# Last expert pair on its own: column-wise last weight loads, repeated bias products, and a rearranged final norm

**Profiler page.** One profiled execution on the slowest core, in us unless ns is written; L12 is line 12 of the kernel. 1 busy time (PEld: TensorE's weight loads), 2 busy tenths in 40 slices (PEclk: granted clock), 3 DMA queues, 4 the chain that ended last, 5 costly groups with the idle time before them and its releaser, 6 DMA issues.

```text
span 1160.6 us, 13704 instructions
## 1 busy us (share of the span) xinstructions
PE 1073.8 (93%) x5487; PEld 536.4 (46%) x5487; DVE 365.2 (31%) x561; ACT 200.0 (17%) x283; POOL 113.5 (10%) x81
## 2 busy tenths in 40 slices
PE   6999999899999999989898989989998989898986
PEld 5999987543434343434343434343434343334332
DVE  5998896321212121212121212121212121212122
ACT  4536454301000000000000000000000000000001
POOL 3445557100000000000000000000000000000000
PEclk9999999899999999999999998999999999899989
DMA  9665579789999999999999999999999999999992
GB/s 273 222 215 182 156 298 393 274 313 385 426 430 425 431 426 428 429 427 430 427 430 429 428 429 427 430 427 430 429 427 430 427 430 427 430 428 427 428 424 91
DMA packets 57696, 441.49 MB, mean 380 GB/s; under 512 B 6464, under 2 KB 29116, under 8 KB 31996
## 3 DMA queue, kind: packets, MB, share of 16 engines
q1 hardware_dynamic: 54572, 436.80, 91.3%
q0 software_dynamic: 464, 3.69, 0.8%
q10 hardware_dynamic: 2624, 0.50, 0.3%
HBM read 439.90 MB, written 1.06 MB: 380 GB/s over the span
## 4 chain that ended last, share of the span: by engine, by line
PE 54%; DMA 34%; DVE 6%; issue 3%; ACT 1%; POOL 1%; SPq 1%; DVEq 0%; POOLq 0%; ACTq 0%
PE ps L1591 35%; DMA ring<-in_w_gate_up 33%; PE ps L1576 6%; PE ps L1658 2%; PE ps L1350 1%; DVE wlo L937 1%; PE ps L1343 1%; PE ps L1344 1%; PE ps L1491 1%; PE ps L1495 1%; PE ps L1492 1%; PE ps L1697 1%; PE ps L1652 1%; DVE work L988 1%; DMA ring<-in_w_in 1%
## 5 line engine op out<-in xcount | busy, mean ns | idle before, releaser
L1591 PE MATMUL ps<-ring,work 128*64 128x512 f32 x3040 | 696.6, 610 | 58.0 <-DMA ring<-in_w_gate_up 51.6
L1591 PEld LDWEIGHTS ps<-ring,work 128*64 128x64 f32 x3040 | 225.5, 140 | 502.2 <-issue 485.3
L1248 DVE TENSOR_SCALAR work<-ps 128x512 f32<-128x512 f32 x32 | 22.1, 692 | 435.2 <-PE ps L1591 434.6
L1269 DVE TENSOR_TENSOR work<-work,ps 128x512 f32<-128x512 f32 x64 | 44.0, 688 | 238.3 <-PE ps L1697 238.3
L869 ACT ACTIVATE work<-work 128x512 f32<-128x512 f32 x32 | 20.2, 631 | 538.9 <-DVE work L1248 537.3
L598 POOL TENSOR_SCALAR small<-small 128x1 f32<-128x1 f32 x6 | 2.1, 354 | 904.2 <-ACT work L899 901.5
L1343 PE MATMUL ps<-xg,whi 128*128 128x256 f32 x352 | 87.3, 286 | 0.5 <-ACT whi L711 0.5
L609 POOL TENSOR_TENSOR wlo<-work,whi 128x1024 fp32r<-128x1024 f32 x30 | 79.8, 2661 | 76.2 <-ACT whi L711 76.1
L1344 PE MATMUL ps<-xg,whi 128*128 128x256 f32 x352 | 86.3, 283 | 0.0
L1576 PEld LDWEIGHTS ps<-work 128*128 128x128 f32 x544 | 67.7, 198 | 15.5 <-issue 15.5
L1576 PE MATMUL ps<-work 128*128 128x128 f32 x544 | 72.6, 287 | 0.7 <-DVE work L1222 0.7
(11 more groups left out here) (207 smaller groups left out, 623.4 us busy)
## 6 DMA issues: line engine op xcount, KB each, us to landing
ring<-in_w_gate_up SPq DMA_DIRECT2D x125, 2048.0 KB, 26.8
ring<-in_w_down SPq DMA_DIRECT2D x59, 2048.0 KB, 26.8
work<-in_w_in SPq DMA_DIRECT2D x22, 1024.0 KB, 5.4
ring<-in_w_down SPq DMA_DIRECT2D x10, 1024.0 KB, 8.5
work<-in_w_out SPq DMA_DIRECT2D x8, 1024.0 KB, 5.0
ring<-acum_scratch POOLq DMA_DIRECT2D x1, 2048.0 KB, 7.4
work<-in_w_gate_up SPq DMA_DIRECT2D x1, 2048.0 KB, 16.9
ring<-in_w_gate_up SPq DMA_DIRECT2D x2, 1024.0 KB, 6.7
```

The source lines that it names most:

```text
L1269: ins = dve.tensor_tensor(h[:, t, cols], h[:, t, cols], ps[:, ADD_BANKS[n], :], ALU.add)
L1591: mm = pe.matmul(ps[a * 64:a * 64 + 64, bank, :], lhs[:, a * 64:a * 64 + 64], w[a], start=first, stop=last, skip_group_check=True)
```

**Timings so far.**

- median of 3 runs: 1164.06 us (1161.09 to 1167.45)
- profiled execution, own time: 1162.29 us
- its span: 1160.6 us
- TensorE busy: 1073.8 us (93%)
- VectorE busy: 365.2 us (31%)
- ScalarE busy: 200.0 us (17%)
- GpSimd busy: 113.5 us (10%)
- HBM over the span: 380 GB/s; steady 40ths of the span 424 to 431 GB/s
- first 40th of the span (the mixer's input weights): 273 GB/s
- chain that ended last: TensorE 54%, DMA 34%, VectorE 6%, issue 3%, ScalarE 1%, GpSimd 1%

**Computes.**

```python
for expert e, its tokens xb:
    gu = xb @ w_gate_up[e] + b_gate_up[e]          # (1024 x 2048)
    gate = min(gu[:, :1024], 7); up = clip(gu[:, 1024:], -7, 7)
    hid = (up + 1) * (gate * sigmoid(1.702 * gate))
    out = hid @ w_down[e] + b_down[e]              # (1024 x 1024)
    y[tokens] += out * router_gate
h = h + y
return h * rsqrt(mean(h * h) + 1e-5) * final_norm_w
```

**Change tried.**

- Loads of the last pair: the last two gate/up chunks are loaded gate columns first, then up columns, each half with a semaphore of its own. The last two down chunks, before in halves by rows, come in three parts: columns 0 to 511 of all four row groups, then columns 512 to 1023 of two row groups, then of the other two.
- TensorE in the last pair: waits by those parts; no gather and no bias products for a next pair; the two bias products of down are issued three times over with the same result.
- VectorE: the last two pairs stand outside the loop. The last has no selection or gather for a next pair; its four additions follow each other, then the product with the final norm's weights.
- ScalarE takes the squares by half rows as each addition is done and scales the first 128 tokens; VectorE scales the other 128 in one operation with the weights. GpSimd adds the two half sums first. Each output tile has its own semaphore.

```diff
-                for c in range(RING + 1, 2 * CHUNKS - 2):
+                for c in range(RING + 1, 2 * CHUNKS - 6):
                     sp.wait_ge(chunk_done, done + (t * 2 * CHUNKS + c - RING + 1))
                     load_chunk(t * 2, c)
 
                 for half in range(2):
+                    for c in range(2 * CHUNKS - 6, 2 * CHUNKS - 4):
+                        slot = (c - 1) % RING
+                        sp.wait_ge(chunk_done, done + (t * 2 * CHUNKS + c - RING + 1))
+                        src = w_gate_up[PAIRS * 2 - 2 + c % 2, 768:1024, :].rearrange("(p k) n -> p k n", p=P)
+                        cols = slice(half * 1024, half * 1024 + 1024)
+                        sp.dma_start(ring[:, slot, :].rearrange("p (k n) -> p k n", k=2)[:, :, cols], src[:, :, cols])\
+                            .then_inc(ring_full[slot] if half else last_upper, 16)
+                for c in range(2 * CHUNKS - 4, 2 * CHUNKS - 2):
+                    sp.wait_ge(chunk_done, done + (t * 2 * CHUNKS + c - RING + 1))
+                    load_chunk(t * 2, c)
+
+                for part_, (rows_, cols) in enumerate(((slice(0, 4), slice(0, 512)), (slice(0, 2), slice(512, 1024)),
+                                                       (slice(2, 4), slice(512, 1024)))):
                     for c in range(2 * CHUNKS - 2, 2 * CHUNKS):
                         slot = (c - 1) % RING
                         sp.wait_ge(chunk_done, done + (t * 2 * CHUNKS + c - RING + 1))
-                        src = w_down[PAIRS * 2 - 2 + c % 2, 512:1024, :].rearrange("(p k) n -> p (k n)", p=P)
-                        sp.dma_start(ring[:, slot, half * 2048:half * 2048 + 2048],
-                                     src[:, half * 2048:half * 2048 + 2048])\
-                            .then_inc(ring_full[slot] if half else last_half, 16)
+                        src = w_down[PAIRS * 2 - 2 + c % 2, 512:1024, :].rearrange("(p k) n -> p k n", p=P)
+                        sp.dma_start(ring[:, slot, :].rearrange("p (k n) -> p k n", k=4)[:, rows_, cols],
+                                     src[:, rows_, cols])\
+                            .then_inc((last_left, last_middle, ring_full[slot])[part_], 16)
...
+            final = Chain(pool, pool_final)
+
+            def final_root(rnd):
+
+                final.turn(rnd, 4)
+                for t in range(TT):
+                    r = rstd[:, t:t + 1]
+                    pool.wait_ge(last_sq, rnd * 4 + (3 + t))
+                    final.step(pool.tensor_tensor(r, sumsq2[:, 2 * t:2 * t + 1], sumsq2[:, 2 * t + 1:2 * t + 2],
+                                                  ALU.add))
+                    final.step(pool.tensor_scalar(r, r, 1.0 / D, EPS, ALU.mult, ALU.add))
+                    pool.tensor_tensor(r, r, power[:, 0:1], ALU.pow).then_inc(last_rstd, 1)
...
-                    item(rnd * PAIRS + p, rnd * (PAIRS + 1) + p)
+                    item(rnd * PAIRS + p, rnd * PAIRS + p)
+                for n in range(4):
+                    half, t = divmod(n, 2)
+                    act.wait_ge(moe_added, rnd * 4 + (n + 1))
+                    act.activation(squares[n], h[:, t, half * 512:half * 512 + 512], ACT.Square,
+                                   accum_out=sumsq2[:, 2 * t + half:2 * t + half + 1]).then_inc(last_sq, 1)
+                act.wait_ge(last_rstd, rnd * 2 + 1)
+                act.wait_ge(weighted_ready, rnd + 1)
+                act.activation(weighted[0], weighted[0], ACT.Copy, scale=rstd[:, 0:1]).then_inc(out_ready[0], 1)
...
+            def add_last(i, rnd):
+
+                def add(n):
+                    half, t = divmod(n, 2)
+                    cols = slice(half * 512, half * 512 + 512)
+                    dve.wait_ge(add_ps, i * 4 + (n + 1))
+                    dve.tensor_tensor(h[:, t, cols], h[:, t, cols], ps[:, ADD_BANKS[n], :], ALU.add)\
+                        .then_inc(moe_added, 1)
+
+                def weigh(n):
+                    half, t = divmod(n, 2)
+                    cols = slice(half * 512, half * 512 + 512)
+                    dve.wait_ge(moe_added, rnd * 4 + (n + 1))
+                    moe.step(dve.tensor_tensor(weighted[t][:, cols], h[:, t, cols], final_row[:, cols], ALU.mult))
+
+                dve.wait_ge(final_row_loaded, 16)
+                for n in range(4):
+                    add(n)
+                weigh(0)
+                dve.wait_ge(moe_added, rnd * 4 + 3)
+                dve.tensor_tensor(weighted[0][:, 512:1024], h[:, 0, 512:1024], final_row[:, 512:1024], ALU.mult)\
+                    .then_inc(weighted_ready, 1)
+                dve.wait_ge(last_rstd, rnd * 2 + 2)
+                dve.scalar_tensor_tensor(out=weighted[1], in0=h[:, 1, :], scalar=rstd[:, 1:2],
+                                         in1=final_row, op0=ALU.mult, op1=ALU.mult).then_inc(out_ready[1], 1)
+
+            def item(i, g, p, u, rnd, last=False):
+                moe.base, moe.n = rnd * (PAIRS * ITEM_STEPS - 2) + p * ITEM_STEPS, 0
+                if not last:
+                    build_sel(g + 1, p + 1, rnd)
...
+                if last:
+                    add_last(i, rnd)
+                    assert moe.n == ITEM_STEPS - 2
+                    return
...
-                with dve.Fori(0, PAIRS // 2) as t:
+                with dve.Fori(0, PAIRS // 2 - 1) as t:
                     for u in range(2):
                         p = t * 2 + u
                         item(rnd * PAIRS + p, g + p, p, u, rnd)
+                for u in range(2):
+                    p = PAIRS - 2 + u
+                    item(rnd * PAIRS + p, g + p, p, u, rnd, last=(u == 1))
...
-            sent(dve.memset(cnt[:, 3:4], 0.0), moe_added, 1)
-
-            dve.wait_ge(final_row_loaded, 16)
-            for t in range(TT):
-                dve.tensor_tensor(weighted[t], h[:, t, :], final_row, ALU.mult).then_inc(weighted_ready, 1)
-            for t in range(TT):
-                dve.wait_ge(weighted_ready, t + 1)
-                dve.wait_ge(last_rstd, t + 1)
-                dve.tensor_scalar(weighted[t], weighted[t], rstd[:, t:t + 1], None, ALU.mult)\
-                    .then_inc(out_ready, 1)
...
-                    w = [s if s is None else s.rearrange("p (k n) -> p k n", k=2) for s in chunk_pair(step)]
+                    if last_of is not None and step == 3:
+                        pe.wait_ge(last_upper, last_of * 32 + 32)
+                        w = [ring[:, (u * CHUNKS + 2 * step + a - 1) % RING, :] for a in range(2)]
+                    else:
+                        w = chunk_pair(step)
+                    w = [s if s is None else s.rearrange("p (k n) -> p k n", k=2) for s in w]
 
                     if step != 2:
                         pe.wait_ge(xsel_ready, g * 3 + STEP_PARTS[step])
 
+                    last_step = last_of is not None and step == 3
                     upper_first = cold and step < 2
                     for n, kk in ([(n, kk) for kk in range(2) for n in range(4)] if upper_first else
                                   [(n, kk) for n in range(4) for kk in range(2)]):
                         k = 2 * step + kk
+                        if last_step and (n, kk) == (2, 0):
+                            chunk_pair(step)
                         for mm in halves(n, xsel[u][:, k, :], [gate_up_cols(v, kk, n) for v in w],
                                          False, k == KD - 1):
                             if kk == 1 and n == 3:
@@ -1645,10 +1717,13 @@
                     if cold and step < 2:
                         gather(g, step + 1)
 
-                gather(g + 1, 0)
-                gather(g + 1, 1)
-
-                for n in range(2):
+                if last_of is None:
+                    gather(g + 1, 0)
+                    gather(g + 1, 1)
+                else:
+                    pe.wait_ge(selg_ready, i + 1)
+
+                for n in (0, 1) if last_of is None else (0, 1) * 3:
                     pe.matmul(ps[:, 6 + n, :], sele[0:2 * E, :], bdn_parts[0:2 * E, n * 512:n * 512 + 512], start=True,
                               stop=False, skip_group_check=True)
 
@@ -1657,7 +1732,8 @@
                     for f in range(4):
                         mm = pe.transpose(ps[:, n, f * P:f * P + P], hid[:, pick(512 * n + f, P, 4)], ident[:, :])
                     mm.then_inc(hidT_ps, 1)
-                gather(g + 1, 2)
+                if last_of is None:
+                    gather(g + 1, 2)
                 pe.wait_ge(selg_ready, i + 1)
                 for tt in range(TT):
                     mm = pe.transpose(ps[:, 2, tt * P:tt * P + P], selg[:, tt, :], ident[:, :])
@@ -1665,28 +1741,26 @@
 
                 for step in range(2):
                     c = u * CHUNKS + 8 + 2 * step
-                    parts = 2 if step == 1 and last_of is not None else 1
-                    if parts == 1:
+                    by_part = step == 1 and last_of is not None
+                    if by_part:
```

(107 more changed lines are left out.)

**Forecast.** Weight loads pace the steady pairs; TensorE's chain and a three-engine tail set the end. Down's 4.9 us plus the tail's 0.5 gave 5.4 us, 3.7 with the clock lost, likeliest 4.8: 1159.3 us, range 1156.5 to 1163.

**After the run.** About level: a run takes 0.23% less time than it did.

| | before | changed |
|---|---|---|
| median | 1164.1 us (1161.09 to 1167.88, 20 runs) | 1162.03 us (1158.72 to 1164.34, 20 runs) |
| ratio | | 0.9977, 95% interval 0.9967 to 0.9986 |
| profiled span | 1160.6 us | 1158.6 us |
| TensorE busy | 1073.8 us | 1069.0 us |

The ratio is worth 2.7 us (1164.1 x 0.0023), with an interval of 1.6 to 3.8 us; the two medians lie 2.1 us apart. So all traces are counted here from the start of that step.

What follows compares the result with a forecast made beforehand.

Steps and rivals of the forecast that it cites:

- the two cases of its sum: Whole path of the last pair: 5.4 us saved at best clock, 3.7 us with the clock lost, likeliest 4.8 us.
- Step 3: Last pair's final gate/up step: gate columns first, it starts without a gap and ends at 1123.3, not 1127.1: 3.8 us.
- The gathers: TensorE before down: dropping needless gathers removes 3.09 us and a shorter one, but down's data are the next stop.
- When down's weights arrive: Start of down: data at 1128.2 at 425 GB/s, product from then instead of 1133.06, 4.9 us saved.
- The clock: Start of down: if the pause before 1128.2 costs the clock again, 1.7 us of the saving is lost.
- The tail: After down: squares start earlier, but GpSimd and VectorE have more to do; 0.5 us saved.
- The strongest way to the other side: Last down loads: 2 KB rows drop 425 to 273 GB/s, 5.5 us longer, time 1167 us; slower by over 0.5%: 0.07.

**Why the prediction was right within its range, and 2 to 3 us too optimistic in its centre.**

The forecast was 1159.3 us (1156.5 to 1163), 4.8 us under before, with 0.53 for a change within 0.5%; it came to 1162.03 us, a gain of 2.7 us by the ratio (0.23%) and 2.1 by the medians. That is less than either of the two cases of its sum (5.4 us at full clock, 3.7 with the clock lost); it was the width of the range, and not the sum, that took the result in.

**The main cause.** The change gains because the last gate/up step no longer waits 2.07 us for both halves of its weights, and no longer runs slowly behind that wait: steps 2 and 3 of the last pair (its third and fourth gate/up step) take 15.65 us instead of 19.60. With the rest of the change the down product starts 4.29 us earlier, and then 1.58 us are lost again: having no gathers left to do, TensorE idles 1.60 us for down's weights, the granted clock falls from 1.00 to 0.50, and the product takes 15.53 instead of 13.95 us. With six more bias products in that pause it took 13.95 us, and the kernel's trace was 1.5 us shorter from step 2 on. With the column-wise gate/up loads as the only change to the kernel before, gathers kept, the additions' products started 3.95 us earlier than before, the down product also took 13.95 us, and that trace was 0.8 us shorter than the whole change's.

**Step 3 (forecast 3.8 us): held.** The traces show 3.95 us. The reasoning was that half the data come some 4.9 us earlier and so ahead of the end of step 2. The gate columns landed 6.2 us after its start (issued at 1087.36, landed 27.5 us later), the whole chunks of before 10.8 us after it (1085.91 and 32.4), and step 2 takes 8.8 us; in the trace the two steps are one run.

**The gathers (forecast: no gain, the next stop is down's data): held.** They were 4.2 us of TensorE work. With the column loads alone the down product started 21.58 us after the start of step 2, and leaving the gathers out, with all the rest of the change, brought that only to 21.25. Without the column loads they do matter: with the gate/up chunks loaded whole and all the rest of the change in place, the additions' products started 37.44 us after the start of step 2, against 39.42 before and 36.71 with the whole change. So the two parts mostly buy the same time: there the column loads alone bring 3.95 us, all the rest without them 1.98, and everything together 2.71.

**When down's weights arrive (forecast 20.7 us after step 2's start, 4.9 us saved): mis-sized by 0.6 us.** The down product started at 21.25 us, 4.29 us earlier than before, 0.1 us after its second chunk had landed. The forecast took the loads to go on at 425 GB/s as before. In the kernel before that chunk does land at 20.6 us, and so it does with the gate/up chunks loaded whole and the rest of the change in place, the 2 KB rows of the last down loads included. With the column-wise loads, whose rows are 4 KB, the rate around them was 407 GB/s instead of 425, and the chunk landed at 21.2 us (20.9 to 21.3 over the four kernels that have them). So the loads that close the pause in step 3 delay the next ones by 0.6 us. With 8 KB rows in the last down loads the product started 0.2 us earlier, at 21.03 us, but with the column loads alone, down's rows also at 8 KB, the chunk landed at 21.3 us.

**The clock (forecast: 0 or 1.7 us lost to a half clock at the start of down, the centre between them): the step that failed.** It was left as an open question, though a pause was foreseen and the trace of before has the price of one: after 2.07 us of idling a clock of 0.54 and a step of 8.75 us where 7.0 is usual. The pause came and cost 1.58 us. The forecast's own sum for that case was 3.7 us; with the later data it would have been 3.1, which is what the traces show (from the start of step 2 to the end of the span 53.08 us before and 49.93 after, 3.15 us less), and inside the 1.6 to 3.8 us of the timed runs.

**The tail (forecast 0.5 us, with little from earlier squares because GpSimd and VectorE have more to do): the size held by luck, the reasons did not.** The engines gained more than was counted: 10.52 us from the additions' products to VectorE's last result became 8.83. GpSimd starts as the last addition ends, where before it started 2.16 us after that (1153.53 against 1151.37 us), and its six operations take 3.1 us in all where its four took 3.1. VectorE's fused operation took 1.28 us instead of 0.75, as was foreseen. But the store then took 4.39 us to the end of the span instead of 3.14, which leaves 0.44 us.

**The strongest way to the other side** was that 2 KB rows drop the last loads to 273 GB/s. They went at 382 to 392 GB/s, and TensorE did not wait for them once it had started. Its 1167 us does not follow from its own numbers either: behind a wait until 1143.5 us only a quarter of down's last step is left, by an estimate 1.7 us of its 7.0, or 3.5 at the half clock, which ends at 1147.0, where before ended it. The Trainium skill, "DMA: Bandwidth & Descriptors", section "Why small descriptors are slow (HBM only)", puts a fixed overhead of about 3 cycles on each packet beside its 32-byte beats. By that an estimate for 2 KB is 67 cycles for 64 (4.7% over), for 8 KB 259 for 256 (1.2%); the loss measured here, about 385 against 422 GB/s or 9%, has that direction and is larger.

**What to carry to other kernels.**

Work whose result nobody needs may be what keeps the next product fast: before removing it, ask what TensorE will wait for in its place, and price that wait with the slow stretch that the trace shows behind a wait of the same length. When two repairs shorten the same stretch, the second can gain nothing, as the next arrival of data caps both; here the traces of the column-wise loads alone, and of everything with the pause filled, are 0.8 and 1.5 us shorter than that of the change as it was made, less than the timed runs can resolve. A load that is split into shorter rows to arrive in a better order also moves the loads behind it, here by 0.6 us, so the next arrival has to be priced again and not taken from the trace of before. With a spread of 6 us between executions and effects of 1 us, count each trace from a common event just ahead of the change.

**What the runs showed of the hardware that was not expected.**

- The granted clock fell from 1.00 to 0.50 around the end of a pause of 1.60 us, and around that of one of 1.37 us with the last down chunks in 8 KB rows, each behind light work (pieces of 1.65, 0.74, 0.75 and 0.38 us of TensorE with 0.70 us of idling between them). In the kernel with the gate/up chunks whole the same light work, with no pause between it and down, left the clock at 1.00, and so did a pause of 0.19 us behind six more bias products.
- Loads whose rows were 2 KB went at 382 to 392 GB/s, with 8 KB rows at 418 to 434. The stretch with the 4 KB rows of gate/up went at 407, the same stretch with the chunks whole at 425.
- The final store of two 512 KB tiles landed in 2.7 us in both kernels with the old tail and in 3.5 to 4.0 us in all traces with the new one, although the two issues stand 1.2 to 1.3 us apart in either. A stretch of the changed kernel behind the bulk of the store, below, shows a trickle of 31 GB/s, so a few transfers come late. The reason is open, no kernel was run for it; the later landing takes back 1.25 of the 1.69 us that the new tail gained on the engines.

```profile
1156.70:1157.90 1.20, 0.00 (x0) 0.00 (x0) 0.00 (x0) 0.00 (x0) 0.00 (x0) 0.50 0.08 31
```
